# The fourth activation sum moved into the first up-projection iteration, with GpSimd's low parts interleaved

**Trace summary.** One profiled execution on the slowest core, in us unless ns is written; L12 is line 12 of the kernel. 1 busy time (PEld: TensorE's weight loads), 2 busy tenths in 40 slices (PEclk: granted clock), 3 DMA queues, 4 the chain that ended last, 5 costly groups with the idle time before them and its releaser, 6 DMA issues.

```text
span 1180.5 us, 19196 instructions
## 1 busy us (share of the span) xinstructions
PE 1150.2 (97%) x7668; PEld 995.4 (84%) x7668; DVE 825.7 (70%) x1095; ACT 628.2 (53%) x1007; POOL 619.2 (52%) x316
## 2 busy tenths in 40 slices
PE   7999999989999999999999999999899999999997
PEld 6877767879999999888877777778799999998886
DVE  5998974388888887544565586953868888875444
ACT  6346585545656665223455646656556565653323
POOL 3651132696677675545673210018967675755443
PEclk9999999999999999999999999999999999999999
DMA  6689761735866766736332211213234343442221
GB/s 185 240 219 224 190 207 24 182 119 194 202 200 202 207 225 193 205 124 165 107 105 84 72 37 38 74 36 108 72 121 147 108 147 122 143 140 81 102 89 72
DMA packets 110786, 162.64 MB, mean 138 GB/s; under 512 B 3587, under 2 KB 90986, under 8 KB 110698
## 3 DMA queue, kind: packets, MB, share of 16 engines
q1 hardware_dynamic: 97738, 115.02, 29.9%
q0 software_dynamic: 12800, 46.14, 15.8%
q10 hardware_dynamic: 160, 0.26, 0.1%
HBM read 159.05 MB, written 48.23 MB: 176 GB/s over the span
## 4 chain that ended last, share of the span: by engine, by line
PE 88%; DVE 5%; ACT 3%; POOL 2%; issue 1%; DMA 0%; POOLq 0%; ACTq 0%; DVEq 0%
PE ps L2374 34%; PE ps L2429 10%; PE ps L2425 10%; PE ps L2040 6%; PE ps L2042 6%; PE ps L2041 6%; PE ps L2129 4%; PE ps L2613 4%; PE ps L2175 1%; POOL tt L732 1%; PE ps L2565 1%; PE ps L2160 1%; DVE h_lo L1406 1%; PE ps L2484 1%; ACT h_hi L847 1%
## 5 line engine op out<-in xcount | busy, mean ns | idle before, releaser
L662 POOL TENSOR_TENSOR w_lo<-w_raw,w_hi 128x1024 fp32r<-128x1024 f32 x176 | 459.0, 2626 | 249.1 <-ACT w_hi L806 247.8
L806 ACT ACTIVATE w_hi<-w_raw 128x1024 fp32r<-128x1024 f32 x210 | 220.9, 1054 | 197.7 <-PE ps L2429 77.2
L2374 PE MATMUL ps<-tt,w_hi 128*128 128x256 f32 x1280 | 232.1, 283 | 0.0
L2374 PEld LDWEIGHTS ps<-tt,w_hi 128*128 128x128 f32 x1280 | 199.7, 192 | 0.0
L2374 PE MATMUL ps<-tt,w_lo 128*128 128x256 f32 x640 | 181.1, 283 | 0.0
L1614 DVE TENSOR_TENSOR tt<-act_t,tt 128x512 fp32r<-128x512 f32 x44 | 99.1, 2259 | 101.7 <-ACT tt L1033 101.7
L2040 PE MATMUL ps<-h_hi,w_hi 128*128 128x512 f32 x376 | 153.6, 409 | 4.1 <-DVE h_lo L1406 2.8
L2042 PE MATMUL ps<-h_hi,w_lo 128*128 128x512 f32 x376 | 147.4, 392 | 0.0
L2041 PE MATMUL ps<-h_lo,w_hi 128*128 128x512 f32 x376 | 147.4, 392 | 0.0
L2374 PE MATMUL ps<-h_hi,w_hi 128*128 128x256 f32 x440 | 125.0, 284 | 0.0
L2374 PE MATMUL ps<-h_lo,w_hi 128*128 128x256 f32 x440 | 125.0, 284 | 0.0
(11 more groups left out here) (334 smaller groups left out, 2279.5 us busy)
## 6 DMA issues: line engine op xcount, KB each, us to landing
blocks<-in_w_up POOLq DMA_DIRECT2D x28, 1408.0 KB, 10.5
w_raw<-in_w_up SPq DMA_DIRECT2D x40, 512.0 KB, 3.5
w_raw<-blocks SPq DMA_DIRECT2D x40, 512.0 KB, 3.7
w_raw<-in_w_in SPq DMA_DIRECT2D x19, 1024.0 KB, 5.2
w_raw<-in_w_down SPq DMA_DIRECT2D x18, 1024.0 KB, 4.9
w_raw<-in_w_gate SPq DMA_DIRECT2D x20, 512.0 KB, 3.6
w_raw<-in_w_out SPq DMA_DIRECT2D x8, 1024.0 KB, 5.3
blocks<-in_w_gate POOLq DMA_DIRECT2D x4, 1408.0 KB, 7.2
```

What stands on the lines that cost most here:

```text
L662: pool.tensor_tensor(unit_view(w_lo, at, flat), unit_raw(at, flat), unit_view(w_hi, at, flat).bitcast(F32), ALU.subtract).then_inc(s_lo, 1)
L806: act.activation(unit_view(w_hi, at, flat), unit_raw(at, flat), ACT.Copy).then_inc(s_hi, 1)
L2374: mm = pe.matmul(ps[:, bank, 0:NH], weight[:, k, n], a, start=begin, stop=False, skip_group_check=True)
```

**Old kernel.**

- median of three runs: 1182.57 us
- profiled execution, its span: 1182.27 us, 1180.5 us
- TensorE busy: 1150.2 us (97%)
- VectorE busy: 825.7 us (70%)
- ScalarE, GpSimd busy: 628.2 us, 619.2 us
- first layer, first matmul of the first seven-product iteration: 257.02 us
- second layer, the same: 851.74 us
- GpSimd, one `rest` with nothing beside it: 2.4 us
- VectorE, one half sum with nothing beside it (L1646): 1.2 us

**Computes.**

```python
# first block                                   # second block has the same shape
x = x + mixed                                   # h = h + mix @ w_out
h = rms_norm(x, norm2_g)                        # v = rmsnorm(h, norm_ffn_w)
gate, val = jnp.split(h @ w_up, 2, axis=-1)     # 1024 -> 2 x 2816
gate = jax.nn.silu(causal_depthwise_conv(gate, ffn_dw_w, ffn_dw_b))   # 3 taps
x = x + (gate * val) @ w_down                   # 2816 -> 1024
```

**Change tried.** The fourth activation sum leaves VectorE's work ahead of `rbs` and goes between the convolution of the plain units and the two weight sums. ScalarE makes its high part after `quad` instead of ahead of it. GpSimd no longer makes all four low parts first, but two, then the low parts of the first two weight units, the third, the next weight unit, and the fourth.

```diff
+            def first_parts(lay):
+
+                u = FIRST_BLOCK[lay]
+                cross_lo(lay, 1)
+                cross_lo(lay, 2)
+                rests(u, 2)
+                cross_lo(lay, 3)
+                rests(u + 2, 1)
+                cross_lo(lay, 4)
+
             projected(1, U_OUT + 4)
             inverse_root(2)
             rests(U_UP + 3, 1)
-            for x in range(1, 5):
-                cross_lo(0, x)
-            rests(U_UP + 4, U_IN2 + 2 - U_UP - 4)
+            first_parts(0)
+            rests(U_UP + 7, U_IN2 + 2 - U_UP - 7)
...
             rests(U_UP2 + 3, 1)
-            for x in range(1, 5):
-                cross_lo(1, x)
-            rests(U_UP2 + 4, U_DOWN2 - U_UP2 - 4)
+            first_parts(1)
+            rests(U_UP2 + 7, U_DOWN2 - U_UP2 - 7)
...
-                for x in range(1, 5):
+                for x in range(1, 4):
                     cross_hi(4 * lay + x)
                 for i in range(NC[lay]):
                     if lay and i == 0:
                         quad(i, turned)
                     else:
                         quad(i)
+                cross_hi(4 * lay + 4)
...
                 cross(lay, 3)
-                cross(lay, 4)
                 dve.wait_ge(s_rb, rb_n)
                 dve.tensor_copy(rbs[:], ps[:, 5, :]).then_inc(s_rbs, 1)
...
                     if i == 0:
+                        cross(lay, 4)
                         half_sum(NC[lay], 0)
                         half_sum(NC[lay], 1)
```

**Estimate beforehand.** TensorE was taken to bound the kernel; 1.3 us likeliest lost in the first layer and 1.7 us won in the second gave together -0.4 us, so 1182.0 us, range 1176.5 to 1186.5.

**After the run.** The kernel needs nearly the same time, 0.25% more.

The changed kernel takes 1185.51 us (median of 20 runs, 1183.59 to 1188.06) against 1182.25 us for the kernel before (20 runs), a ratio of 1.0025 with a 95% interval of 1.0019 to 1.0032: slower by 3.3 us, small but clear.

A forecast was written before the change was run, and what follows sets the result against it.

The forecast's parts named there:

- the front's gain: Start of both layers' first seven-product iterations: TensorE's waits and slow clock could go, all 7.7 us, not expected to be kept.
- engines that take turns: Where 128x1024 operations of VectorE and GpSimd overlap, one of VectorE's lasts 3.0 to 3.4 us instead of 1.2.
- the loss in the first layer: The front's gain returns as a wait at the third or fourth product: 0 to 4 us lost, 1.3 likeliest.
- 1.7 us won: Second layer: VectorE's chain ends near 858.8 us, where the fourth product began at 860.45 before; 1.7 us gained.

**Why the prediction was right about the mechanism and wrong about the sign.**

The change moved the fourth activation sum, on VectorE, from ahead of the norm factor's copy to just ahead of the two weight sums, and let GpSimd make low parts of activations and weights in turn. It made the kernel slower by 3.3 us, a ratio of 1.0025 (1.0019 to 1.0032). The forecast was 1182.0 us, 0.4 us faster, in a range of 1176.5 to 1186.5 us: the time lies inside that wide range, on the other side of no change.

**The main cause.** GpSimd's new order puts an operation beside each of the three VectorE operations of 128x1024 (the fourth activation sum and the two weight sums) that stand ahead of the gate multiply which TensorE needs. Before, the first weight sum met next to nothing and took 1.28 us in the first layer and 1.34 in the second. Where both engines work on such operands at once they take turns, and VectorE gets one done every 3.3 us or so instead of every 1.2. Measured from the start of the operation behind the third activation sum to the end of the first gate multiply, VectorE's list takes 18.0 us after the change and took 16.2 before, in the first layer, and 17.9 against 16.2 in the second.

The sum's move brings TensorE earlier to what hangs on this list: by 4.55 us to the third product of the first layer's first seven-product iteration, by 3.34 us to the second product in the second layer, both counted from the start of the norm's diagonal on VectorE. There it now idles for 4.74 and 2.56 us (4.89 and 2.72 from when its next matmul was due), and the granted clock falls behind both waits, to 0.50 and 0.61: the two products take 4.31 and 4.43 us where they took 2.87 and 2.88. In the two profiled executions this adds up to the loss: 4.55 - 4.89 - 1.44 = -1.78 us and 3.34 - 2.72 - 1.55 = -0.93 us. The waits alone would have about cancelled the gain; the slow stretches behind them, 3.0 us in all, make it a loss.

In the table, the third column is the time from the start of that diagonal to the first matmul of the down projection, first layer and second:

| kernel | list, us, layer 1 and 2 | diagonal to down projection, against before, us | time, against before, us |
|---|---|---|---|
| before | 16.2, 16.2 | | |
| the change | 18.0, 17.9 | +1.77, +0.93 | +3.3 |
| GpSimd's order alone | 18.0, 17.9 | +3.71, +0.01 | +4.1 |
| the change, three low parts first | 16.3, 16.2 | +0.06, -2.22 | -0.8 |
| the change, sum of one column | 17.0, 14.6 | +1.02, -3.34 | -1.1 |
| the change, fourth sum behind the weight sums | 14.7, 14.6 | -0.64, -3.33 | -4.4 |

The times are medians; the other columns come from one profiled execution each, and these stood off their medians by 0.0, -1.6, +1.0, -2.5, +2.3 and +2.2 us, in the order of the rows.

GpSimd's order alone, with the fourth sum in its old place, cost 4.1 us: the list was as long, the weights' high parts came late, GpSimd idled 4.32 us for them in the first layer, and the third unit's low part held TensorE for 3.51 us. With the sum moved but the third low part ahead of the weights again, the kernel took 1180.9 us, 0.8 us under the kernel before. By the medians these two add up to the change's +3.3 us, so GpSimd's order carries the loss, though layer by layer they do not add up. And it carries it only while three VectorE operations stand ahead of the gate multiply: with the fourth sum put behind the weight sums the kernel took 1177.33 us, though GpSimd's first six operations were those of the change. The third thing that the change moves, ScalarE's high part of the fourth sum, stood as changed in the kernel of 1180.9 us and so does not explain the loss alone.

The Trainium skill, page "SBUF — State Buffer", section "Who interferes with whom", says that a VectorE instruction with two SBUF inputs contends with a GpSimd instruction that reads SBUF, and that what they contend for is an exclusive lock. The trace agrees: a sum cut to one column still took 2.05 us, until the GpSimd operation beside it ended.

**Right: the front's gain.** Up to 7.7 us of waits and slow clock were to go from the front. The waits of 2.84 and 1.87 us are gone and the one of 1.32 us is down to 0.44; the first weight unit's low part was forecast for about 252.3 us and ended at 252.8, with the layer's start 0.5 us later.

**Right: engines that take turns, and the loss in the first layer.** The loss there was put at 0 to 4 us, 1.3 likeliest, with a slow stretch of the clock perhaps, and was 1.77. Fourth sum, two weight sums and VectorE's weight part were forecast to end between 267.3 and 269 us, and ended at 269.3. The sum behind that forecast is short: two bank scalings and two gate multiplies stand between the weight sums and the weight part and took 2.8 us, which four turns of 3.4 us from 253.5 us leave out.

**Wrong: the second layer.** The step that failed is "1.7 us won" there, against 0.93 us lost. It let VectorE's chain of fourth sum, two weight sums and weight part end near 858.8 us and hold TensorE at the fourth product alone, with no slow clock. The chain did end at 859.1 (857.54 + 1.55), by some luck: the 2.8 us are left out here too, and the weight part took 1.55 us and not a turn of 3.4. But TensorE was held earlier, by another engine. The second product of the iteration needs the banks that the turned copies leave; ScalarE makes four of these behind the high part of the first weight sum, which began at 851.60 us, and that sum was now the second operation of the three. So TensorE stood from about 852.2 to 854.75 us, 2.56 us, and the slow clock behind it cost 1.55 us more. Together that is the 2.6 us between 1.7 won and 0.93 lost, most of what separates the forecast of -0.4 us from the measured +3.3. The missing term is a wait by way of a third engine's order, with its slow restart. In the first layer the same kind of omission, the gate multiply that frees the third product's bank, cost little in the sum: the weight part, which ended at 269.30 us, would have held the fourth product (begun at 269.51) about as long.

**Not settled:** how much of the 3.3 us between the medians is the clock. Its slow stretches differ between executions, as below, and 0.6 us of the 3.3 are not found in the two places measured.

**What to carry to other kernels.**

Before an operation is moved out of one engine's critical stretch, list everything behind its new place in that engine's order and who waits for it, through the other engines' orders too: here a bank's release and four copies on ScalarE stood behind it. Count operations of VectorE and GpSimd that would lie side by side, and price each pair at its turn (3.3 us here) and not at its own time (1.2 us). An engine's short idle time ahead of a wait is the place for its independent work: with the third low part in such a gap the kernel took 1180.9 us, and without it 1185.5.

**What the runs showed of the hardware that was not expected.**

In these traces a wait's length does not tell whether the clock falls behind it. After 2.18 us of idle time (fourth sum behind the weight sums) the next 2.8 us ran at 0.50, after 2.80 us (three low parts first) at 1.00. The windows of these two kernels, in this order:

```profile
264.99:267.80 2.81, 2.81 (x13) 2.81 (x14) 2.81 (x2) 0.00 (x0) 2.28 (x1) 0.50 0.88 272
```

```profile
262.80:265.60 2.80, 2.80 (x23) 2.80 (x24) 2.70 (x3) 0.87 (x2) 2.80 (x2) 1.00 0.95 308
```

In the same time 13 matmuls ran in one and 23 in the other. 0.50 is the lower of the two levels (1.2 GHz), and the two slow stretches of the change cost 1.44 and 1.55 us. By an estimate from these, one such stretch more or fewer moves an execution by some 1.5 us: the profiled execution with three low parts first, whose clock stayed at 1.00 at these places in both layers, took 1178.4 us, 2.5 us under its kernel's median. So stages are best compared from an event of their own. The Trainium skill, page "TensorE: Matmul & The Clock Gate", section "What's actually happening", calls the number of slow matmuls "run-variable" for one and the same kernel; the stretch ahead of the sliding attention agrees, where the change alters nothing: it followed a wait of 1.76 us in one trace and 1.75 us in the other, and ran at 0.83 and 1.00.

And an operation of one column cost VectorE 2.05 us beside a GpSimd operation, where one of 1024 columns took 3.08, so making such an operation smaller gives back only the lesser part while the collision stays.
